# Earlier turn of the attention queries on ScalarE and VectorE, a later split of one weight chunk, and another order of the last two FFN tiles

**Profiler page.** How to read it: one execution, slowest core, us unless ns; L and a number is a source line. 1 busy time by engine, 2 the same in 40 slices (tenths; PEclk the granted TensorE clock), 3 DMA queues, 4 the chain that set the end, 5 groups by cost and what they waited for, 6 DMA issues and landing times.

```text
span 540.3 us, 8444 instructions; the slowest of 8 cores (532.8 to 540.3 us)
## 1 busy us (share of the span) xinstructions
PE 495.4 (92%) x3138; PEld 444.4 (82%) x3138; DVE 390.0 (72%) x710; ACT 300.0 (56%) x542; POOL 52.1 (10%) x74
## 2 busy tenths in 40 slices
PE   3999589999999999999988987959999999999994
PEld 3897468899999888988988976749899888998882
DVE  4968966999952425666788846687877787778774
ACT  7766768666634325333754525566655655655642
POOL 0013310000242000212012010020000000000000
PEclk9989869999999999999999988978999999999998
DMA  7744161222150004000423596735666666666632
GB/s 200 241 144 152 39 187 64 79 75 78 54 173 1 1 0 157 2 0 1 141 93 119 174 210 203 233 117 166 205 221 205 210 204 207 217 213 201 217 116 64
DMA packets 22472, 72.69 MB, mean 135 GB/s; under 512 B 3759, under 2 KB 4023, under 8 KB 22432
## 3 DMA queue, kind: packets, MB, share of 16 engines
q1 hardware_dynamic: 21568, 69.17, 41.3%
q0 software_dynamic: 864, 2.99, 2.2%
HBM read 71.29 MB, written 0.86 MB: 134 GB/s over the span
## 4 chain that ended last, share of the span: by engine, by line
PE 70%; DMA 10%; DVE 8%; ACT 5%; issue 3%; POOL 1%; DVEq 0%; SPq 0%; POOLq 0%; ACTq 0%
PE ps L213 17%; PE ps L205 11%; PE ps L207 11%; PE ps L206 11%; DMA w_raw<-in_weights 9%; PE ps L214 8%; DVE w_lo L1119 3%; ACT w_hi L686 3%; PE ps L1900 3%; PE ps L1888 2%; PE ps L1879 2%; PE ps L1902 1%; PE ps L1880 1%; DMA x_in_t<-in_x_t 1%; PE ps L1989 1%
## 5 line engine op out<-in xcount | busy, mean ns | idle before, releaser
L1119 DVE TENSOR_TENSOR w_lo<-w_raw,w_hi 128x1024 fp32r<-128x1024 f32 (+3 forms) x125 | 147.4, 1181 | 59.8 <-ACT w_hi L686 58.9
L213 PE MATMUL ps<-h,w_hi 128*128 128x416 f32 x512 | 160.3, 373 | 5.7 <-DVE w_lo L1119 2.3
L686 ACT ACTIVATE w_hi<-w_raw 128x1024 fp32r<-128x1024 f32 (+3 forms) x125 | 127.5, 1022 | 45.8 <-DMA w_raw<-in_weights 32.7
L214 PE MATMUL ps<-h,w_lo 128*128 128x208 f32 x512 | 133.8, 261 | 0.0
L213 PEld LDWEIGHTS ps<-h,w_hi 128*128 128x128 f32 x512 | 98.0, 191 | 9.9 <-issue 5.0
L214 PEld LDWEIGHTS ps<-h,w_lo 128*128 128x128 f32 x512 | 99.7, 195 | 1.2
L205 PE MATMUL ps<-w_hi,h 128*128 128x512 f32 (+3 forms) x208 | 74.2, 357 | 10.6 <-DVE w_lo L1119 9.6
L206 PE MATMUL ps<-w_hi,h 128*128 128x512 f32 (+3 forms) x208 | 73.3, 352 | 0.0
L207 PE MATMUL ps<-w_lo,h 128*128 128x512 f32 (+3 forms) x208 | 73.2, 352 | 0.0
L205 PEld LDWEIGHTS ps<-w_hi,h 128*128 128x128 f32 (+1 forms) x208 | 40.4, 194 | 16.2 <-issue 9.0
L207 PEld LDWEIGHTS ps<-w_lo,h 128*128 128x128 f32 (+1 forms) x208 | 40.4, 194 | 5.4
(11 more groups left out here) (258 smaller groups left out, 964.0 us busy)
## 6 DMA issues: line engine op xcount, KB each, us to landing
w_raw<-in_weights SPq DMA_DIRECT2D x114, 512.0 KB, 4.4
x_in_t<-in_x_t SPq DMA_DIRECT2D x7, 512.0 KB, 6.7
w_raw<-in_weights SPq DMA_DIRECT2D x8, 256.0 KB, 3.4
negA<-negA_scratch POOLq DMA_DIRECT2D x1, 832.0 KB, 5.2
x_own<-in_x_rows POOLq DMA_DIRECT2D x1, 832.0 KB, 12.0
out_y<-y_n SPq DMA_DIRECT2D x4, 208.0 KB
w_raw<-in_weights SPq DMA_DIRECT2D x2, 408.0 KB, 7.6
x_in_t<-in_x_t SPq DMA_DIRECT2D x2, 256.0 KB, 4.7
```

The source lines that it names most:

```text
L213: pe.matmul(out, w_hi, x, start=first, stop=False, skip_group_check=True)
L214: return pe.matmul(out[:, 0, :], w_lo, x[:, 0, :], start=False, stop=last, skip_group_check=True)
L686: act.activation(w_hi[:, c % RING, 0:width(c)], raw[:, c % RAW, 0:width(c)], ACT.Copy).then_inc(w_hi_done, 1)
L1119: dve.tensor_tensor(w_lo[:, c % RING, 0:n], raw[:, c % RAW, 0:n], w_hi[:, c % RING, 0:n].bitcast(F32), ALU.subtract).then_inc(w_split, 1)
```

**Starting point.**

| what | value |
|---|---|
| time, median of 3 runs | 558.47 us (543.99, 558.47, 558.87) |
| the profiled execution | 542.38 us, span 540.3 us on its slowest core |
| spans of the 8 cores | 532.8 to 540.3 us, mean granted clock 0.964 to 0.974 |
| PE busy | 495.4 us (92%) |
| DVE busy | 390.0 us (72%) |
| ACT busy | 300.0 us (56%) |
| chain that ended last | PE 70%, DMA 10%, DVE 8%, ACT 5% |

**Computes.**

```python
def block_layer(x, ...):
    h = rmsnorm(x, norm_mix_pre)
    z = h @ w_in                                     # 1024 -> 4880 columns
    aq, ak, av, mq, mk, mv, mo, gate_pre, ga, gm = split(z)
    a_out = axial_gqa(aq, ak, av, q_norm, k_norm) @ w_attn_o      # 8 query heads, 2 key heads of 64
    m_out = bidir_mlstm(mq, mk, mv, mo, gate_pre, b_if, mlstm_norm) @ w_mlstm_o   # 4 heads of 128
    merged = sigmoid(ga) * a_out + sigmoid(gm) * m_out
    x = x + rmsnorm(merged @ w_out, norm_mix_post)
    h = rmsnorm(x, norm_ffn_pre)
    u = h @ w_up                                     # 1024 -> 2 * 2816
    gate, val = u[..., :D_FF], u[..., D_FF:]
    gate = dwconv_centred(gate, conv_w, conv_b)
    y = (gelu(gate) * val) @ w_down                  # 2816 -> 1024
    return x + rmsnorm(y, norm_ffn_post)

def axial_gqa(q, k, v, q_norm, k_norm):
    q, k = rmsnorm(q, q_norm), rmsnorm(k, k_norm)    # for each head
    q, k = apply_rope(q, cos, sin), apply_rope(k, cos, sin)
    return softmax(q @ k.T * HEAD_DIM ** -0.5) @ v
```

**Change tried.** On ScalarE the copy of the first query half moves ahead of the first mLSTM query job, that of the second half ahead of the second job and of the weight chunks `mq 3` and `mo 0`, and both halves are kept before `mq 3`. On VectorE each half is rotated ahead of the scaling of the mLSTM queries beside it, the second key half is lowered ahead of the second rotation, and `lower(mq 3)` moves behind `least(0)`, the minimum over the first unit's scores. On TensorE the last two FFN tiles are multiplied for the first half of the rows first, then for the second.

```diff
@@ ScalarE
+            repeat_queries(0)
             keep_job(0)
             high(CHUNK["mq", 2])
-            repeat_queries(0)
+            repeat_queries(1)
+            keep_queries(0)
             keep_job(1)
+            keep_queries(1)
             high(CHUNK["mq", 3])
-            repeat_queries(1)
             high(CHUNK["mo", 0])
-            keep_queries(0)
-            keep_queries(1)
@@ VectorE
             lower(CHUNK["mq", 1])
+            turn_queries(0)
             dve.wait_ge(rows_kept, 1)
             scale_queries(0)
-            turn_queries(0)
+            keep_keys(1)
+            turn_queries(1)
             keep_job(0)
-            turn_queries(1)
-            keep_keys(1)
             scale_queries(1)
             lower(CHUNK["mq", 2])
             keep_queries(0)
+            keep_queries(1)
             keep_job(1)
-            keep_queries(1)
-            lower(CHUNK["mq", 3])
...
             least(0)
+            lower(CHUNK["mq", 3])
+            least(1)
             lower(CHUNK["mo", 0])
-            least(1)
             lower(CHUNK["mo", 1])
@@ TensorE
-            for f in range(NFF - 2, NFF):
-                pe.wait_ge(w_split, CHUNK["down", f] + 1)
-                pe.wait_ge(ff_split, f + 1)
-                if f < NFF - 1:
-                    for t in range(2):
-                        for half in range(2):
-                            down(f, t, half)
             for t in range(2):
-                for half in range(2):
-                    down(NFF - 1, t, half).then_inc(last_down, 1)
+                for f in range(NFF - 2, NFF):
+                    if t == 0:
+                        pe.wait_ge(w_split, CHUNK["down", f] + 1)
+                        pe.wait_ge(ff_split, f + 1)
+                    for half in range(2):
+                        last = down(f, t, half)
+                        if f == NFF - 1:
+                            last.then_inc(last_down, 1)
```

**Effect.** Run time went down by 1.0%.

The kernel became faster by about one per cent: the ratio of the new time to the old is 0.9898, 95% interval 0.9865 to 0.993. On 543 us that is 5.5 us, between 3.8 and 7.3. A second timing on another occasion gave 0.9918, interval 0.9901 to 0.9936, which is 4.4 us. The medians of all 17 runs, 556.07 us before and 539.55 us after, differ by more only because a part of each set ran with the TensorE clock of half a chip lowered, and by chance more of those before; the ratios leave such runs out. The profiled execution took 542.87 us.

What follows compares the result with a forecast made beforehand. The prediction took the kernel to be bound by TensorE nearly throughout; 2.3 us ahead of the attention and 1.3 us at the end sum to 3.6 us, giving 540.4 us from 543.99, range 536 to 557.

Steps and rivals of the forecast that it cites:

- the size of the head: Ahead of the attention: scores start about 2.5 us earlier; 2.3 us taken, between keeping all 2.5 and half, 1.3 us.
- the half granted clock: Ahead of the attention: TensorE's clock still falls to half near 65 us; its return, until now about 78 us, sets the gain kept.
- the tail: At the kernel's end: first half of the rows ready about 1.4 us earlier, second half ends about 1.3 us earlier.
- The base: Whole kernel: the 3.6 us gain was taken from the run of 543.99 us, giving 540.4 us.
- The range up to 557 us: Whole kernel: 536 to 557 us, since earlier timed runs spread from 543.99 to 558.87 and the change narrows nothing there.
- ScalarE's idle time for an mLSTM job: Ahead of the attention: ScalarE stood 3.81 us, then split a weight chunk, and could have served the second query half earlier.
- a rotation that ends 1 us later: On VectorE ahead of the attention: with the key part going first, the rotation ends about 1 us later than before.
- its start of the transposes: On TensorE ahead of the scores: transposes of the second query half start near 66.5 us instead of 68.06.
- a stall for the last tile's low part: At the last FFN tile: low part ends at 528.19 us, just before TensorE wants it; late inputs were the strongest risk.

**Why the prediction fell short.**

The forecast was a gain of 3.6 us and 540.4 us: 2.3 us from an earlier start of the attention scores, 1.3 us from an earlier finish of the first half of the rows at the end. The changed kernel took 0.9898 times the old one's time in the first timing (0.9865 to 0.993, 5.5 us) and 0.9918 in the second (0.9901 to 0.9936, 4.4 us). 3.6 us is 0.66% of 543.99, below the first interval. The mechanism held at both ends of the kernel; the size was too small.

**The main cause.** Ahead of the attention TensorE waited for query parts that ScalarE and VectorE served late. With both engines' new order the scores start 2.48 us earlier (10.81 instead of 13.29 us behind the start of the second key transposes, the mark from which these moments are counted; mean over the 8 cores), and the first transposes of the probabilities 2.75 us earlier. That is two thirds of the 4.14 us that the two changed stretches show in the traces; the changed kernel without the new order at the end ran at 0.9955 of the old time (0.9926 to 0.9984).

**The step that failed: the size of the head.** The forecast had the scores 2.5 us earlier and took 2.3, a value between keeping all of it and keeping half, in case the half granted clock ended at the same moment as before. It did not. Before, it ended 19.3 us behind the mark in the mean of the 8 cores, afterwards 16.3 us: 3.0 us earlier, so nothing of the gain was lost. Before, the stretch at half clock lasted 10.2 us on seven cores and 13.7 on one; afterwards 6.8 on five and 10.2 on three. The term was 2.75 us in the first pair of executions, and 2.64 between the means of three executions with the old head and three with the new one, not 2.3. The 0.27 us by which the stretch from the scores to the probabilities is shorter (7.11 instead of 7.38) are not clear of spread: with the old head it took 7.08 and 7.25 us in two other kernels. With the tail's 1.39 us the sum is 4.0 to 4.1 us, about 0.75%, which lies in both intervals (0.7 to 1.35% and 0.64 to 0.99%), where the forecast's 0.66% lies only at the edge of the second. What the rest of the 4.4 or 5.5 us is, if it is more than spread, stays open: the unchanged stretch between head and tail was 0.33 and 1.04 us shorter in two executions of the changed kernel, and went from 0.35 longer to 0.55 shorter in kernels that left it alone as well.

**The base was weak too.** The forecast subtracted from one run of 543.99 us. On later occasions the kernel before took 542.63 us (median of 35 runs) and 542.43 (of 17), and beside the latter the changed kernel took 537.83 (of 6). Of the 2.6 us by which 540.4 was too long for that, 1.6 lie in the base and 1.0 in the gain. The range up to 557 us covered the spread of three runs; it spoke of that spread and not of the gain, which was what could be worked out from the rows.

**ScalarE's idle time for an mLSTM job was the lever, but not alone.** The forecast put the gain down to ScalarE, which stood 3.81 us for that job and then split a weight chunk ahead of the query copy, and counted VectorE's new order as a rotation that ends 1 us later. On core 3 it did end 0.8 us later behind the mark (7.57 instead of 6.74 us). With ScalarE's order alone the scores start only 1.41 us earlier; with VectorE's alone they start when they did (13.35 against 13.29 us); with both, 2.48. ScalarE's order delays the high part of the first mLSTM job, for which VectorE then stands 1.02 us, and VectorE's order puts the 1.21 us reduction of the second key half into that gap. That reduction also had to come before the second query transposes, since in this program they overwrite the PSUM banks it reads: with ScalarE's order alone TensorE's 3.8 us wait ended with it. So what the forecast booked as a cost was the removal of the next wait, though its start of the transposes, 1.5 us earlier, was close to the 1.8 us measured.

**The late split of the fourth mLSTM chunk** sits behind the first minimum. On core 3 the exponential behind that minimum ended at 73.41 us and the probabilities' transposes began at 76.40 in the changed kernel, and at 75.91 and 78.91 before: TensorE was still at its queued matmuls, so this step had about 3 us to spare either way. The move was not tried alone.

**The tail came as forecast.** The forecast had the first half ready two groups of matmuls earlier, VectorE free for the second, 1.3 us less; the tail became 1.39 us shorter. All four profiled executions with the new order end 6.58 to 6.59 us behind the start of the last matmul, those without it 7.97 to 7.99, and the kernel with this change alone shows it too. VectorE still goes straight from one half to the other: on core 3 it finished the first half until 526.80 us and began the second at 526.72, while ScalarE's squares of the first bank of that half, for which it also waits, were done at 526.37. So some 0.3 us of the first half may still lie in the way. The forecast's doubt, a stall for the last tile's low part, came close: on core 3 that part ended at 521.82 us and the group of matmuls that waits for it started at 521.97, 0.23 us behind the matmul before, as in an unbroken row. Only the next one came 0.28 us behind instead of 0.23, on all 8 cores, so a stall there cost at most some 0.05 us. A timing of the tail alone could not show its gain (0.9997, 0.9973 to 1.0021).

**The clock.** As forecast it still falls, on core 3 at about 65 us. It matters less than it looks: with 24 matmuls in the wait whose results nobody reads, it stayed full through the scores on three of eight cores, whose probabilities' transposes came 1.9 us earlier, while the scores on those cores started no sooner. The mean over all cores gained 0.44 us. The page "TensorE: Matmul & The Clock Gate" of the Trainium skill, section "Wait — 56ns, not 53.3ns?", gives 426.7 ns between the starts of 512-column matmuls at 1.2 GHz and 215.7 at 2.4. At half clock the trace agrees: 0.43 us between the scores' starts in the changed kernel (69.52 to 69.95). At full clock it shows 0.23 us (66.62 to 66.85, on a core that kept it), a little more than the page's figure.

**What to carry to other kernels.**

Where two helper engines serve a third in turn, move what the third waits for ahead on both, and put the displaced step where one of them would otherwise stand for the other: here ScalarE's order alone brought the scores forward by 1.4 us, VectorE's alone by nothing, both by 2.5 us. At the end of a kernel, finish one half of an accumulated output early, so that its finishing lies less in the way of the second half's (1.39 us here). And count from a mark just ahead of the change: the slowest core's span (540.7 us against 540.3) showed none of a 4 us gain.

**What was not expected of the hardware.**

How far the cores have come ahead of the attention differs from core to core and from run to run by as much as the change is worth or more: the second key transposes began between 55.1 and 59.4 us before and between 56.8 and 61.4 after. And 24 added matmuls in the wait did not hold the granted clock reliably: on five of eight cores it fell later instead, between 11.3 and 13.0 us behind the start of the second key transposes. On three of these the probabilities' transposes came at 18.78 to 19.25 us, later than the changed kernel's mean of 17.92, and on the three cores that kept the full clock at 16.03 to 16.04. Why those three kept it is not shown.
